# A hybrid decoder trunk: weight loads held behind the last tile of most FFNs, and issued one by one in the convolution mixer

### Which function is being tuned?

```python
def trunk(x, ...):                       # 4 layers, D = 1024, DFF = 2816
    for i in range(4):
        h = h + 0.5 * rmsnorm(swiglu(rmsnorm(h, g[0]), ffn_w_in[i, 0], ffn_w_down[i, 0]), g[1])
        xm = rmsnorm(h, g[2])
        m = (conformer_conv, short_gated_conv, chunk_gmlp, multiscale_pool)[i](xm, ...)
        h = h + rmsnorm(m, g[3])
        h = h + 0.5 * rmsnorm(swiglu(rmsnorm(h, g[4]), ffn_w_in[i, 1], ffn_w_down[i, 1]), g[5])

def swiglu(x, w_in, w_down):
    gate, up = jnp.split(x @ w_in, 2, axis=-1)
    return (jax.nn.silu(gate) * up) @ w_down

def conformer_conv(x, buf, w_in, conv_w, conv_b, ln_g, ln_b, w_out):
    a = x @ w_in
    glu = a[..., :D_MODEL] * jax.nn.sigmoid(a[..., D_MODEL:])
    ext = jnp.concatenate([buf, glu], axis=1)
    c = depthwise_conv(ext, conv_w) + conv_b          # width 31
    return jax.nn.silu(layernorm(c, ln_g, ln_b)) @ w_out, ext[:, -30:]
```

### What was edited?

Three parts. (1) A new call of `w_hold` in the lane of an FFN stage: from the moment when the last tile of its second product begins (new flag `last`) until that tile's `xn` of the next stage is there, no weight load is issued. It is made at nine of the 21 stage changes: not ahead of the first or third mixer, not in the FFN before the pooling. (2) In the convolution mixer, from the last input weight's load until the convolution is done (`convd`), weight loads are issued one by one: each waits for the one before it. (3) The scheduler's model of a SyncE transfer beside weight loads takes another form.

```diff
--- before.py
+++ after.py
@@ -248,9 +248,9 @@
             d = max(start + 1.2, self.dfree[q]) + mb / 0.25
         else:
             d = max(start + 1.2, self.dfree[q])
-            m1 = min(mb, max(0.0, 0.125 * (self.dfree['pool'] - d)))
-            d += m1 / 0.125 + (mb - m1) / 0.25
-            self.dfree['pool'] += m1 / 0.25
+            late = min(10.0, max(0.0, self.dfree['pool'] - d))
+            self.dfree['pool'] += mb / 0.25 if late else 0.0
+            d += late + mb / 0.25
         self.dfree[q] = d
         tok = (sk, self.dcount[sk])
         self.tend[tok] = d + 0.8
@@ -777,6 +777,8 @@
             slot = {}
             cap = 0
             held = False
+            single = False
+            last = None
 
         def slot_off(k):
             return ring0 + WS.slot[k] * SLOT_BYTES
@@ -800,17 +802,32 @@
                 WS.slot[k] = s
                 WS.nxt += 1
                 if kind == 'cast':
-                    p.dma('pool', [(A.at(slot_off(k), [SLOT_EL], BF16), wst[arg])], ('w', s), reads=reads, writes=[('ws', s)], mb=1.0)
+                    if WS.single and WS.last is not None:
+                        reads = list(reads) + [('ws', WS.last)]
+                    WS.last = s
+                    tok = p.dma('pool', [(A.at(slot_off(k), [SLOT_EL], BF16), wst[arg])], ('w', s), reads=reads, writes=[('ws', s)], mb=1.0)
                 elif kind == 'raw':
                     p.dma('sp', [raw_src(arg, k)], ('wr', s), writes=[('ws', s)], mb=0.5)
                 S.set(('slot', key))
-
-        def w_hold(flag):
+                if WS.single and kind == 'cast':
+                    WS.held = True
+
+                    def more(tok=tok):
+                        yield p.t(tok)
+                        WS.held = False
+                        w_pump()
+                    S.spawn(more())
+
+        def w_hold(flag, reads=None, since=None):
             def rel():
+                if since is not None:
+                    yield Flag(since)
+                    WS.held = True
                 yield Flag(flag)
                 WS.held = False
-                w_pump(ids8('xn', flag[2]))
-            WS.held = True
+                w_pump(ids8('xn', flag[2]) if reads is None else reads)
+            if since is None:
+                WS.held = True
             S.spawn(rel())
 
         def slot_of(key):
@@ -1089,6 +1106,8 @@
             for ti, t in enumerate(taus):
                 P = t.P
                 bb = None
+                if ti == len(taus) - 1:
+                    S.set(('last', k))
                 for kb, key in enumerate(keys):
                     def fn(b, kb=kb, key=key):
                         ps, pids = pair(t, b if bb is None else bb)
@@ -1334,6 +1353,14 @@
                         t2 = p.op('dve', fns, reads=rd, writes=[('xr', b, 'v')], cost=0.9)
                         yield p.t(t2) - 0.3
                 S.set(('xr', k, i), max(p.t(t1), p.t(t2)))
+
+            def sparse():
+                yield Flag(('slot', (g_, 'ai', 3, 1)))
+                WS.single = True
+                yield Flag(('convd', k))
+                WS.single = False
+                w_pump()
+            S.spawn(sparse())
 
             def xr_all():
                 yield Flag(('init', k))
@@ -2155,6 +2182,9 @@
                 sp = lambda t, b: chain(k, t, b, True)
 
             def lane():
+                if k + 1 < NSTG * NG and (l, s) != (3, 0) and KINDS[(k + 1) % NSTG][:2] not in (('M', 0), ('M', 2)):
+                    e = groups[(k + 1) // NSTG][0][-1].idx
+                    w_hold(('xn', k + 1, e), None, ('last', k))
                 yield from ffn_down(k, g_, l, s, taus, sp)
                 start(k + 1)
             S.spawn(lane())
```

### Where does the old version spend its time?

How to read it: one execution, slowest core, us unless ns; L and a number is a source line. 1 busy time by engine, 2 the same in 40 slices (tenths; PEclk the granted TensorE clock), 3 DMA queues, 4 the chain that set the end, 5 groups by cost and what they waited for, 6 DMA issues and landing times.

```text
span 4607.2 us, 75177 instructions; the slowest of 8 cores (4585.2 to 4607.2 us)
## 1 busy us (share of the span) xinstructions
PE 4512.8 (98%) x27160; PEld 2421.9 (53%) x27438; DVE 1736.2 (38%) x2955; ACT 1234.9 (27%) x2326; POOL 613.6 (13%) x1104
## 2 busy tenths in 40 slices
PE   8998999999999999999999989999999999999999
PEld 5555656556555555565644464444644445444544
DVE  2366232373232542326232472323723236132622
ACT  3136121232221331224121252122321215121421
POOL 1112010111010120102010111111111112010210
PEclk9999999999999999999999999999999999999999
DMA  9337537266363463635555356263563634644361
GB/s 180 61 69 139 100 59 130 47 104 114 55 114 58 90 119 56 119 60 94 100 134 106 61 95 110 51 123 54 104 118 56 118 58 87 123 83 97 62 117 42
DMA packets 257609, 422.74 MB, mean 92 GB/s; under 512 B 143695, under 2 KB 166479, under 8 KB 257230
## 3 DMA queue, kind: packets, MB, share of 16 engines
q0 software_dynamic: 88624, 319.79, 40.6%
q1 hardware_dynamic: 168622, 98.12, 9.1%
HBM read 682.40 MB, written 12.71 MB: 151 GB/s over the span
## 4 chain that ended last, share of the span: by engine, by line
PE 92%; DMA 2%; DVE 2%; issue 2%; ACT 1%; SPq 0%; POOL 0%; DVEq 0%; ACTq 0%; POOLq 0%
PE ps L83 92%; DVE big L88 1%; ACT big L85 1%; DMA big<-wst 1%; DVE big L86 1%; DMA big<-big 1%; PE ps L84 1%; SPq L242 0%; DMA big<-gains 0%; DMA big<-xp 0%; DVE big L89 0%; POOL big L86 0%; DVEq L167 0%; DVE big L87 0%; POOL big L242 0%
## 5 line engine op out<-in xcount | busy, mean ns | idle before, releaser
L83 PE MATMUL ps<-big 128*128 128x512 bf16 (+9 forms) x26668 | 4490.9, 337 | 72.1 <-ACT big L85 12.8
L83 PEld LDWEIGHTS ps<-big 128*128 128x128 bf16 (+3 forms) x26946 | 2391.2, 98 | 2147.8 <-issue 112.1
L85 ACT ACTIVATE big<-ps 128x384 f32<-128x384 f32 (+7 forms) x1323 | 818.4, 621 | 2819.8 <-PE ps L83 2745.7
L86 DVE TENSOR_TENSOR big<-ps,big 128x384 bf16<-128x384 f32 (+6 forms) x1211 | 829.7, 685 | 1853.4 <-PE ps L83 1831.2
L88 DVE SCALAR_TENSOR_TENSOR big<-big 128x1024 bf16<-128x1024 f32 (+9 forms) x593 | 585.7, 993 | 181.6 <-POOL big L86 115.9
L242 POOL DMA_DIRECT2D big<-wst x608 | 325.9, 539 | 2373.0 <-PE ps L83 2229.1
L85 ACT ACTIVATE big<-big 128x1024 bf16<-128x1024 f32 (+8 forms) x458 | 346.7, 773 | 495.7 <-DVE big L88 321.9
L86 POOL TENSOR_TENSOR big<-big 128x1 f32<-128x1 f32 (+1 forms) x434 | 265.0, 613 | 1568.6 <-DVE big L87 1336.1
L87 DVE TENSOR_SCALAR big<-big 128x1 f32<-128x1 f32 (+2 forms) x430 | 77.4, 181 | 710.0 <-ACT big L85 698.6
L89 DVE COPY big<-big 32x1136 bf16<-32x1136 bf16 (+3 forms) x281 | 84.1, 299 | 19.8 <-ACT big L85 7.6
L86 DVE TENSOR_TENSOR big<-big 128x384 bf16<-128x384 f32 (+13 forms) x120 | 79.1, 667 | 18.5 <-POOL big L91 8.2
(11 more groups left out here) (10 smaller groups left out, 25.2 us busy)
## 6 DMA issues: line engine op xcount, KB each, us to landing
big<-wst POOLq DMA_DIRECT2D x608, 512.0 KB, 9.5
big<-gains SPq DMA_DIRECT2D x51, 512.0 KB, 10.1
big<-xp SPq DMA_DIRECT2D x16, 512.0 KB, 4.9
yp<-big SPq DMA_DIRECT2D x15, 512.0 KB, 4.8
big<-big SPq DMA_DIRECT2D x64, 71.0 KB, 2.6
big<-big SPq DMA_DIRECT2D x64, 70.8 KB, 3.3
big<-big SPq DMA_DIRECT2D x48, 64.0 KB, 3.7
big<-dwx SPq DMA_DIRECT2D x4, 512.0 KB, 4.3
```

The source lines that it names most:

```text
L83: 'matmul': lambda e, *a, **k: e.matmul(*a, **k),
L85: 'activation': lambda e, *a, **k: e.activation(*a, **k),
L86: 'tensor_tensor': lambda e, *a, **k: e.tensor_tensor(*a, **k),
```

### How fast was the old version?

| what | value |
|---|---|
| median of 3 runs | 4613.29 us (4603.69 to 5513.26) |
| profiled execution, its own time | 4608.79 us |
| its span, slowest core | 4607.2 us |
| spans of the 8 cores | 4585.2 to 4607.2 us |
| TensorE busy | 4512.8 us (98%) |
| mean granted clock, by core | 0.996 to 0.999 |

### Did it help?

About level: a run takes 0.17% less time than it did.

| | before | after |
|---|---|---|
| median | 4609.77 us (16 runs) | 4602.44 us (16 runs) |
| ratio, 95% interval | | 0.9983 [0.9976, 0.9991] |
| profiled span, slowest core | 4607.2 us | 4600.0 us |
| full tiles' worth of TensorE transposes moved | | 14 |

What follows compares the result with a forecast made beforehand. TensorE was taken to bound the kernel. 4613 - 17 (transposes) + 4 (held weights) - 2 (convolution mixer) = 4598 us, a gain of 0.3%; range 4577 to 4616 us in 8 of 10 cases.

Steps and rivals of the forecast that it cites:

- TensorE bounds the kernel, so what is taken off it counts.: TensorE, busy 4512.8 of 4607.2 us: only its 94 us idle and work taken off it can be touched.
- 18 tiles move.: At nine held stage changes, two tiles each leave TensorE's transposes (L84) for transfer, 18 in all.
- A tile is worth 0.95 us.: Per tile off TensorE: 0.65 us for eight transposes plus about 0.3 us of issue gaps before weight loads.
- predicted 17 us: TensorE transposes at stage changes: 18 tiles at 0.95 us each, 17 us saved in all.
- The held weights cost 4 us.: During a hold of 15 to 20 us no weights start; five ring slots are still full; 4 us charged.
- The convolution mixer gives 2 us back.: Weight loads one by one in the convolution mixers can give back little: 2 us over both.
- The way to the other side: the next FFN runs out of weights after the five slots that are still full.: Held loads come late; nine stage changes lose 4 us each, more than transposes give: 4630 us; no chance of its own stated.

### Why was the prediction right in direction, and twice too large?

The change made the kernel 7.3 us faster (4609.77 to 4602.44 us, ratio 0.9983 [0.9976, 0.9991]). The main cause is its new hold: no weight load is issued from the start of an FFN's last tile until that tile is transposed for the next stage. So the weight queue is empty when the last tiles are ready, and 14 tiles are transposed by a DMA transfer and not by TensorE, which bounds the kernel. The number of TensorE transposes fell from 492 to 380. With the hold alone the mean span of a core fell by 7.7 us; with everything but the hold there was no gain (ratio 1.0003 [0.9993, 1.0012]). When the 120 tiles that the kernel before sends by transfer were put on TensorE, it took 60.0 us more, 0.50 us a tile, and 14 x 0.50 = 7.0 us.

The forecast of 4598 us lies 4.4 us from the measured time, and part of that is luck: it was counted from 4613.29 us, the median of three runs, where 16 give 4609.77. The predicted gain of 15 us from there would be 4594.8, 7.6 us off. The stated range, 4577 to 4616 us, also held the case of no gain.

- *TensorE bounds the kernel, so what is taken off it counts.* Held.
- *18 tiles move.* 14 did. I took all 48 full tiles that go by TensorE at stage changes for tiles that the weight queue decides, 2.3 a change. 22 of them are fixed in the code; when the condition that the weight queue be nearly empty was taken away altogether, only 26 moved. The call sites of `chain`, which hands a finished tile on to the next stage, show this before any run.
- *A tile is worth 0.95 us.* 0.50. This is the step that was mis-sized most. The 0.65 us of transposing was near the rows' busy time (0.61), which counts overlap with the neighbours (the next matmul starts 0.45 us after the first transpose). The 0.3 us of issue gaps was no price of a tile: those gaps were 19.8 us with 492 transposes and 25.2 with 380, and they stand before weight loads, which run beside matmuls, while TensorE's transposes themselves waited for data alone (13.0 us before). Of the predicted 17 us, 10 were never there. By the Trainium skill's page "TensorE: Matmul & The Clock Gate", Part 4, a transpose of 128x128 takes about 275 ns in a kernel. One took 225 ns in the mean here; eight times the page's figure would be 2.2 us, as an estimate, and the trace shows that they do not add up so: eight in a row overlap and took 0.61 us.
- *The held weights cost 4 us.* They cost nothing that shows: with the hold alone TensorE waited 1.6 us for weights (mean of the cores), before 3.5. The hold was also shorter than the 15 to 20 us that I assumed: at the one stage change looked at, the loads began 8.7 us later.
- *The convolution mixer gives 2 us back.* Its part of the change, weight loads one by one, took time. In the three kernels that have it, TensorE's transposes waited 7.6 to 8.1 us for the norm, in the three without it 1.5 to 1.8; beside the hold it added 4.6 to 5.8 us to all waits of TensorE. In the second convolution mixer the weight queue stood 11.0 us for its own transfers. By the spans the loss is 2.8 ± 1.5 us (with the hold alone a core's mean span fell by 7.7 us, with hold and single loads by 4.9). What the scheduler's new model of transfers does is not settled: with hold and model the spans fell by 10.5 us, 2.8 ± 1.5 more than with the hold alone, while the waits hardly moved.
- *The way to the other side: the next FFN runs out of weights after the five slots that are still full.* It did not happen: with the change TensorE waited 4.2 us for weights in the mean of the cores, before 3.5.

The sum of the parts fits within its error: by the mean of the slowest cores the hold alone gave 4606.4 - 4597.1 = 9.3 us and everything but the hold took 4607.9 - 4606.4 = 1.5 us, together a gain of 7.8; by the mean spans 7.7 - 2.6 = 5.1 ± 1.7; 7.3 was measured. The predicted 15 us was 17 - 4 + 2, of which the first term is about 7, the second 0, and the third a loss.

What I had left out altogether is what the condition on the weight queue protects. With 26 tiles sent by transfer beside running loads the kernel took 4811.7 us, 202 us more. So a transfer gains half a microsecond if the queue is empty, and these 26 cost some 7 us of mean core span each (176.1 / 26). With the hold the longest transfer on the slowest core landed after 7.7 us, beside running loads after 31.8. By these prices a hold that ended too early would cost far more than it could gain; no run tried one.

### What carries over to other kernels?

Before a share of work is called movable, go through the call sites that fix where it runs, and price one unit by putting a known number of units the other way: 120 tiles moved gave a price that 14 tiles alone would not have shown well. Idle time in front of a kind of instruction is not a cost of that instruction, and it need not go when the instruction goes. A change with several small parts is worth taking apart: here one part gave the gain and another took some of it back.

### What did the runs show of the hardware?

When tiles were sent by transfer beside running loads too, a transposing transfer that lands in 3.1 us in the median took up to 31.8 us to land beside 512 KB weight loads, and its issue on the SyncE queue took up to 16.6 us where it takes 1.2 in the median. Why so long can be read from the packets. The 14 transfers more of the changed kernel brought 14784 packets more on their queue (168622 to 183406, page part 3): 1056 packets of about 250 B each for one transfer. A weight packet has 3.6 KB (319.79 MB in 88624). The queues of core 1 from 687 to 714 us, the wait of 25.6 us (packets, MB, share of the 16 engines):

```profile
q0 software_dynamic: 1063, 3.83, 92.4%
q1 hardware_dynamic: 1123, 0.54, 10.5%
```

The transfer's queue and the weight queue moved almost the same number of packets, and the weights seven times the bytes; in this core's three waits of 19.8 to 21.6 us the counts are 929 to 1035 and 1036 to 1183, and only in its last long one, from 4558 to 4583 us, are they far apart, 707 and 1432. The Trainium skill's page "DMA: Bandwidth & Descriptors", section "Queues, rings and completion order", says that the engines take the queues in turn, packet by packet; the trace agrees. So, by these counts, a transfer of many small packets lands when about as many large ones have gone by: 1056 of 3.6 KB are 3.8 MB, the bytes of seven weight loads.

The waits cost clock as well. The windows view of core 1 in that run, around its wait of 25.6 us (start and end, length, busy time of each engine, granted clock, DMA share, GB/s):

```profile
660.00:687.00 27.00, 26.64 (x161) 13.48 (x160) 13.89 (x24) 7.68 (x16) 9.16 (x17) 1.00 0.57 91
689.00:714.00 25.00, 0.00 (x0) 0.00 (x0) 0.00 (x0) 0.23 (x1) 0.00 (x0) 0.54 1.03 163
714.00:718.00 4.00, 3.77 (x15) 2.20 (x16) 0.00 (x0) 0.44 (x1) 0.00 (x0) 0.50 0.78 217
718.00:722.00 4.00, 4.00 (x29) 2.67 (x28) 0.98 (x2) 0.44 (x1) 1.11 (x2) 0.98 0.92 232
```

The granted clock was 1.00 (2.4 GHz) while TensorE was busy, 0.54 in the mean of the wait, and 0.50 (1.2 GHz) in the first 4 us of work after it, in which 15 matmuls ran where the next 4 us have 29. Over the span the same 26946 matmuls of core 1 were busy for 4528.8 us, before 4501.5. Of the 206.4 us by which this core's span is longer (4795.8, before 4589.4), some 27 are thus slower matmuls and not waits.

Cores of one execution differ by more than this change: in the executions after, cores with a granted clock of 0.998 took 4584.0 us in the mean (12 cores), those with 0.996 took 4596.7 (28).
